# Attention stage of a decoder step: convolution operations interleaved in pairs over 39 blocks, first scores ahead of later turns, last projection stores in another order

## The chip, the cores and the metric

The kernel runs on one core of one Trainium2 chip. Its time is the device time of one execution in microseconds (us). The core has five engines that run side by side: TensorE (PE; its weight loads are listed as PEld), VectorE (DVE), ScalarE (ACT), GpSimd (POOL) and SyncE (SP, which here only issues DMAs). They are tied together by semaphores that the program counts up and waits for.

## The reference, cut to what matters

The program is one inference step of one layer for a prompt of 2048 rows and eight decode rows. The part that matters here is the first projection and the mixers:

```python
proj = h @ w_in                                   # 2048 x 1024 times 1024 x 2560
q, k, v, u_val, u_gate = jnp.split(proj, ...)
branches = [banded_dilated_branch(q, k, v, rel_bias, w, d) for w, d in ((128, 1), (512, 4), (2048, 16))]
att = combine_branches(branches)                  # 8 heads x 64, combined by softmax denominators
glu = u_val * jax.nn.sigmoid(u_gate)
cext = jnp.concatenate([conv_buf, glu], axis=1)
conv = jax.nn.silu(layernorm(causal_dwconv(cext, conv_w, conv_b), ln_g, ln_b))   # 31 taps, 512 channels
new_k, new_v = kext[:, -WIN_MAX:], vext[:, -WIN_MAX:]   # the caches, moved on by one row
new_conv = cext[:, -(CONV_W - 1):]                # the last 30 gated rows
```

A branch of the attention takes blocks of 128 queries and, for each, the keys of its own block and of the one before: scores, bias, row maximum, exponential, row sum, product with the values. Behind the mixers come the output projection, a router and 32 experts, and a final normalisation.

## The kernel before

**Projection** (`setup_and_projection`). The prompt is worked through in 16 tiles of 128 rows. For each tile TensorE makes five chunks of 512 columns (gate, value, q, k, v of `COLUMNS`); ScalarE copies q, k and v out (`qkv`, L507), and SP stores them from two buffers used in turn (`store_qkv`, L343). SP's program has a fixed order within a tile: `copy_rows` 0, q, `copy_rows` 1, k, a finished stretch of the convolution (`store_conv`, L347), `copy_rows` 2, v, `copy_rows` 3. Each `copy_rows` (L353) is a copy of a quarter of one decode row's cache, about 1 MB, from memory to memory; nothing in this stage waits for it, but it runs on the same 16 DMA engines and the same queue of SP. Behind the last tile SP issues the store of the last 30 gated rows (`new_conv_prompt`, L391) and then waits for all its stores of outputs and of q, k, v, though not for the cache copies. Then the stage ends with a barrier of all engines.

**Convolution.** Most of it is done on VectorE in the projection. What the last tile leaves over, 512, 384, 256 and 128 columns of the four channel groups c = 0 to 3, is done by VectorE in the attention stage: per group 32 operations (31 taps, added up in an even and an odd sum, and one addition of the two), 128 in all, one group after the other. Each tap waits for the tap before the last, which wrote the same sum. All groups share one buffer for the odd sum.

**Attention** (`prompt_attention`). There are 48 blocks: 0 to 15 of dilation 1, 16 to 31 of dilation 4, 32 to 47 of dilation 16. A block is *wide* when it has a block of keys before it (256 keys a query) and *narrow* otherwise (128): narrow are 0, then 16, 20, 24 and 28, and all from 32 on. The engines' programs are software pipelined over these blocks. For block n:

- PE (`round_`): the scores of n (L1215), the turned output of n-2 (L1221), the transposes of the probabilities of n-1 (L1230), the transposes of q of block n+2 (L1186) and, once DVE and ACT have copied the last probabilities out, of k of block n+2 (L1196), and the product with the values of n-1 (L1252).
- DVE (`round_`): `maxima` of n (a memset of a pause cell, L1052, then four operations for each half of the heads, L1056, and L1059), `take_probs` of n-1 (L1065 behind a wide block, L1069 behind a narrow one), a first share of the convolution, `take_columns` of n-1 (L1073, which waits for L1252), and a second share of the convolution. Twelve of the 128 operations run ahead of block 0 (`BEFORE`), then four in each round (`EACH`): two in the first share, two in the second. The last ones are in round 28.
- ACT (`round_`): copies of q and k of n+1 (`take_qk`, L1100, L1102), of the output of n-2 (L1113), of half of the probabilities of n-1 if wide (L1119), the exponentials of n (L1132), and `ahead`, which issues loads for later stages; in round 46 it waits for the stores of the convolution (`conv_out`) and loads the decode queries over the arena (L1149).
- POOL stores each block's output and statistics (L997, L995), and between the blocks of dilation 4 and those of dilation 16 the four convolution sums (L1007).
- SP loads q, k and v of coming blocks.

Ahead of the loop PE turns q and k of block 0 and then q and k of block 1, and only then comes the first `scores`. ACT copies both pairs out ahead of the exponentials of block 0.

Of the kernel before, what the change touches and what calls it, by code (L numbers as in the profile page):

```python
# [17 lines left out]
P = 128  # L18
# [10 lines left out]
TAPS = 31  # L29
# [195 lines left out]
def setup_and_projection(nc, t, dr, const, K, const_at, state):  # L225
# [7 lines left out]
    with ExitStack() as ctx:  # L233
# [84 lines left out]
        with nc.Block() as block:  # L318
            @block.sync
            def _(sp):  # L320
# [47 lines left out]
                for i in range(TILES):  # L368
                    sp.wait_ge(h_ready, i + 1)
                    if i + 1 < TILES:  # L370
                        sp.dma_start(X[:], t["x_prompt"][0, (i + 1) * P:(i + 2) * P, :]).then_inc(x_in, 16)
                    if i == 0:
                        for n in range(3):
                            store_qkv(i, n)
                        store_decode()
                        for part in range(4):
                            copy_rows(i, part)
                        continue
                    copy_rows(i, 0)
                    store_qkv(i, 0)  # L380
                    copy_rows(i, 1)
                    store_qkv(i, 1)
                    for c, stretch in finishing(i - 1):
                        store_conv(i - 1, c, stretch)
                    copy_rows(i, 2)
                    store_qkv(i, 2)
                    if i == 2:
                        store_newest()
                    copy_rows(i, 3)
                sp.wait_ge(glu_ready, TILES)  # L390
                sp.dma_start(t["new_conv_prompt"], SIG[P - TAPS + 1:P, :]).then_inc(tail_out, 16)  # L391
                sp.wait_ge(conv_out, 16 * (TILES - 1))
                sp.wait_ge(tail_out, 48)
                for signal in qkv_out:
# [393 lines left out]
def prompt_attention(nc, t, dr, const, state):  # L788
# [61 lines left out]
    def wait(engine, signal, value):  # L850

        if not (isinstance(value, int) and value <= 0):
            engine.wait_ge(signal, value)

    with ExitStack() as ctx:
# [39 lines left out]
        columns = [(window(c, TILES - 1)[0] * P, (TILES - window(c, TILES - 1)[0]) * P) for c in range(KC)]  # L895
        place_of = [KC * SPAN + sum(w for _, w in columns[0:c]) for c in range(KC + 1)]
        SUMS = [arena[:, place_of[c]:place_of[c] + columns[c][1]] for c in range(KC)]
        ODD = arena[:, place_of[KC]:place_of[KC] + SHARED * P]
        CONV = TAPS + 1
        BEFORE, EACH = 12, 4  # L900

        def at_bank(h):

# [15 lines left out]
        with nc.Block() as block:  # L919
# [69 lines left out]
            @block.gpsimd  # L989
            def _(pool):  # L990
                def store(g, b, r, first):
                    q = g.q
                    pool.wait_ge(nm_ready, g.count(0, 2, 2))
                    pool.wait_ge(exp_done, g.count(0, 2, 2))
                    pool.dma_start(dilated(dr["stat"][b], DILATIONS[b], r, first, P), ML[q][:]).then_inc(ml_out[q], 16)  # L995
                    pool.wait_ge(o_taken, g.count(0, 1, 1))
                    pool.dma_start(dilated(dr["num"][b], DILATIONS[b], r, first, P), O[q % 2][:]).then_inc(o_out[q % 2], 16)  # L997

                with pool.Fori(0, SEGMENT) as s:
                    for q in range(4):  # L1000
                        store(Round(s, q, 0), 0, 0, pool.snap(s * (4 * P) + q * P))
                with pool.Fori(SEGMENT, 2 * SEGMENT) as s:
                    for q in range(4):
                        store(Round(s, q, SEGMENT), 1, pool.snap(s - SEGMENT), q * P)
                pool.wait_ge(conv_step, KC * CONV)
                for c in range(KC):
                    pool.dma_start(dr["conv"][c * P:(c + 1) * P, columns[c][0]:], SUMS[c]).then_inc(conv_out, 16)  # L1007
                with pool.Fori(2 * SEGMENT, 3 * SEGMENT - 1) as s:
                    for q in range(4):
                        store(Round(s, q, 2 * SEGMENT), 2, pool.snap(s * 4 + (q - 8 * SEGMENT)), 0)  # L1010
                for n in range(4):
                    pool.wait_ge(ml_out[n], 16 * (BLOCKS // 4 - 1))
                for n in range(2):
                    pool.wait_ge(o_out[n], 16 * (BLOCKS // 2 - 2))
                pool.wait_ge(conv_out, 16 * KC)
                for signal in state["cache_out"]:
                    pool.wait_ge(signal, 16 * 4 * DEC)

            @block.vector
            def _(dve):  # L1020
                def convolve(first, count):

                    for x in range(first, min(first + count, KC * CONV)):
                        c, j = divmod(x, CONV)
                        w = columns[c][1]
                        even, odd = SUMS[c], ODD[:, 0:w]
                        if j == 0:
                            ins = nc.vector.tensor_scalar(even, ext[:, c, 0:w], taps[:, c, 0:1], taps[:, c, TAPS:TAPS + 1], ALU.mult, ALU.add)
                        elif j == 1:
                            wait(dve, conv_step, CONV * c)  # L1030
                            ins = nc.vector.tensor_scalar(odd, ext[:, c, 1:1 + w], taps[:, c, 1:2], None, ALU.mult)
                        elif j < TAPS:
                            out = (even, odd)[j % 2]
                            dve.wait_ge(conv_step, x - 1)
                            ins = nc.vector.scalar_tensor_tensor(out=out, in0=ext[:, c, j:j + w], scalar=taps[:, c, j:j + 1], in1=out, op0=ALU.mult, op1=ALU.add)
                        else:
                            dve.wait_ge(conv_step, x)
                            ins = nc.vector.tensor_tensor(even, even, odd, ALU.add)
                        ins.then_inc(conv_step, 1)

                convolve(0, BEFORE)

                def maxima(g):
                    b, wide = branch(g.at), keys(g.at) * P
                    ml = ML[g.q]
# [29 lines left out]
                def round_(g):  # L1075
                    maxima(g)
                    if g.at:
                        take_probs(g, 1)
                    convolve(BEFORE + EACH * g.at, EACH // 2)
                    if g.at:  # L1080
                        take_columns(g, 1)
                    convolve(BEFORE + EACH * g.at + EACH // 2, EACH // 2)
                    if g.at == 4 * SEGMENT - 1:

                        dve.wait_ge(bias_in[1], 16)
                        dve.wait_ge(bias_in[2], 16)
# [9 lines left out]
            def _(act):  # L1096
# [58 lines left out]

                def round_(g):
                    start = g.fixed and g.at < 2
                    if not (g.fixed and g.at == BLOCKS - 1):
                        take_qk(g, -1)
                    if not start:  # L1160
# [17 lines left out]
            def _(pe):  # L1178
# [77 lines left out]

                def round_(g):
                    scores(g)
                    begun = not (g.fixed and g.at < 2)
                    more = not (g.fixed and g.at + 2 >= BLOCKS)  # L1260
                    if begun:
# [34 lines left out]
                first = Round(0, 0, 0)  # L1296
                turn_q(first, 0)
                turn_k(first, 0)
                pe.wait_ge(qt_ready, 1)
                turn_q(first, -1)  # L1300
                pe.wait_ge(kt_ready, 1)
                turn_k(first, -1)
                rounds(pe, round_)
                last = Round(STEPS - 1, 3, STEPS - 1)
                pe.wait_ge(o_taken, last.count(2, 1, 1))
# [1602 lines left out]
```

## Time and profile before

| What | us |
|---|---|
| median of three runs (lowest, highest) | 2226.41 (2221.24, 2227.82) |
| the profiled execution, its own time | 2228.26 |
| span of its trace | 2226.8 |
| projection, steady part | 97 to 543 |
| attention | 543 to 893.6 |
| experts | 1200 to 2140 |

The profiled execution is 1.85 us above the median of the runs, and its span leaves 1.5 us of it outside. Times in the trace count from the span's start. A block's period is the time from its first score matmul to that of the next block.

### The profile page before, as it was taken

To read this page: it belongs to the slowest core of one execution; us is meant where nothing else is said; L and a number is where in the kernel's file an instruction comes from. 1 tells how busy PE (TensorE), PEld (TensorE's weight loads), DVE (VectorE), ACT (ScalarE), POOL (GpSimd) and SP (SyncE) were. 2 spreads that over 40 slices of the span, in tenths; PEclk is the share of its full clock that TensorE was granted. 3 is DMA by queue.
4 is the path that set the end of the run, shared out by engine and by line. 5 is a ranking of instruction groups with operands and counts; after the bars stand their busy time and mean duration, and the time that the engine had idled before them with its cause. 6 is when DMAs were issued, how large, how long until landed. Compare 5 with 4: busy or idle time off the path is not lost. (4 is left out here: it accounts for less than half of the span.)

```text
span 2226.8 us, 40762 instructions
## 1 busy us (share of the span) xinstructions
PE 1992.8 (89%) x13272; PEld 1593.8 (72%) x13273; DVE 1592.2 (72%) x3130; ACT 1050.1 (47%) x2040; POOL 538.9 (24%) x558
## 2 busy tenths in 40 slices
PE   6999999997898988659999479999899998999976
PEld 3788888886777776448888468788687876778732
DVE  2558888986888777769998558764546675648757
ACT  2312111111778888035454257654446564648623
POOL 1013444550111121214555311101100101010156
PEclk9999999998999999779999689999999999999989
DMA  8686555556546477876777179976567897769968
GB/s 255 225 290 233 205 182 187 204 181 215 192 142 221 149 253 267 282 222 202 273 255 268 53 277 397 350 290 247 193 250 250 303 326 269 268 245 378 398 230 311
DMA packets 221182, 553.18 MB, mean 248 GB/s; under 512 B 28793, under 2 KB 43473, under 8 KB 219928
## 3 DMA queue, kind: packets, MB, share of 16 engines
q1 hardware_dynamic: 174045, 431.85, 55.6%
q0 software_dynamic: 25088, 75.71, 9.4%
q10 hardware_dynamic: 21955, 44.42, 5.8%
q8 instruction: 52, 0.85, 0.2%
q14 instruction: 42, 0.34, 0.0%
HBM read 456.95 MB, written 167.56 MB: 280 GB/s over the span
## 5 line engine op out<-in xcount | busy, mean ns | idle before, releaser
L2522 DVE TENSOR_TENSOR LO<-WIDE,HI 128x2048 fp32r<-128x2048 f32 x128 | 287.0, 2284 | 86.7 <-ACT HI L2444 86.7
L620 DVE SCALAR_TENSOR_TENSOR arena<-arena,tapw 128x512 f32<-128x512 f32 (+3 forms) x435 | 266.3, 691 | 0.0
L2444 ACT CAST HI<-WIDE 128x2048 fp32r<-128x2048 f32 x128 | 238.2, 1909 | 25.7 <-PEq L205 16.1
L425 POOL TENSOR_TENSOR STATS<-STATS,K 128x1 f32<-128x1 f32 x16 | 150.0, 9377 | 300.3 <-ACT H L477 300.3
L2522 DVE TENSOR_TENSOR LO<-W2E,HI 128x2048 fp32r<-128x2048 f32 x64 | 143.8, 2289 | 91.7 <-ACT HI L2444 90.9
L1132 ACT ACTIVATE PR<-SBX,NM 128x256 f32<-128x256 f32 (+1 forms) x384 | 171.8, 456 | 1.9 <-DVE NM L1059 1.8
L752 PE MATMUL PJ<-WIN_H,HTH 128*128 128x512 f32 x640 | 161.2, 394 | 10.0 <-ACT HTH L483 10.0
L758 PE MATMUL PJ<-WIN_H,HTL 128*128 128x512 f32 x640 | 158.7, 390 | 0.0
L764 PE MATMUL PJ<-WIN_L,HTH 128*128 128x512 f32 x640 | 158.7, 390 | 0.0
L2444 ACT CAST HI<-W2E 128x2048 fp32r<-128x2048 f32 x64 | 118.8, 1904 | 59.5 <-issue 39.0
L752 PEld LDWEIGHTS PJ<-WIN_H,HTH 128*128 128x128 f32 x640 | 119.1, 189 | 38.6 <-ACT HTH L483 13.5
L507 ACT ACTIVATE arena<-PJ 128x512 f32<-128x512 f32 x48 | 28.6, 602 | 247.6 <-PE PJ L764 247.6
L758 PEld LDWEIGHTS PJ<-WIN_H,HTL 128*128 128x128 f32 x640 | 119.8, 188 | 25.6 <-issue 0.8
L764 PEld LDWEIGHTS PJ<-WIN_L,HTH 128*128 128x128 f32 x640 | 119.8, 188 | 25.5 <-issue 0.8
L2384 POOL DMA_INDIRECT XG<-h_rows,IDX x41 | 50.0, 1219 | 332.1 <-PE XP L2581 264.0
L2597 PE MATMUL YP<-HI,GH 128*128 128x512 f32 x320 | 86.1, 412 | 4.7 <-ACT GH L2482 0.4
L1056 DVE CUSTOM_DVE_ANT_0 SBX<-S,WAD 128x256 f32<-128x256 f32 (+1 forms) x256 | 87.9, 399 | 2.8 <-issue 2.7
L2482 ACT CAST GH<-GP 128x256 fp32r<-128x256 f32 x80 | 29.7, 373 | 127.3 <-PE GP L2587 124.9
L2592 PE MATMUL AE<-HI,XH 128*128 128x512 f32 x320 | 81.6, 398 | 8.8 <-issue 8.8
L1230 PE MATMUL TB<-K,PR 128*128 128x128 f32 x600 | 80.8, 278 | 8.8 <-ACT PTS L1119 8.3
L2388 POOL DMA_DIRECT2D IDX<-slot_tokens x40 | 23.1, 577 | 263.9 <-issue 239.6
L997 POOL DMA_DIRECT2D branch_rows<-O x44 | 23.8, 540 | 256.1 <-ACT O L1113 256.1
(360 smaller groups left out, 4474.7 us busy)
## 6 DMA issues: line engine op xcount, KB each, us to landing
WIDE<-in_w_expert_gate SPq DMA_DIRECT2D x64, 1024.0 KB, 8.5
WIDE<-in_w_expert_up SPq DMA_DIRECT2D x64, 1024.0 KB, 10.2
W2E<-in_w_expert_down SPq DMA_DIRECT2D x64, 1024.0 KB, 9.9
expert_rows<-YE ACTq DMA_DIRECT2D x40, 512.0 KB
expert_rows<-NOROWS POOLq DMA_DIRECT2D x11, 1536.0 KB, 11.7
X<-in_x_prompt SPq DMA_DIRECT2D x31, 512.0 KB, 7.8
WAD<-in_w_ada SPq DMA_DIRECT2D x13, 1024.0 KB, 6.8
QN<-q_rows SPq DMA_DIRECT2D x48, 256.0 KB, 3.6
```

What stands on the lines that cost most here:

```text
L425: pool.tensor_tensor(MS[:], SSQ[:], const("eps"), ALU.add).then_inc(ms_ready, 1)
L620: ins = nc.vector.scalar_tensor_tensor(out=out, in0=src, scalar=tap, in1=out, op0=ALU.mult, op1=ALU.add)
L752: nc.tensor.matmul(PJ[:, n], HTH[:, k], WH[:, n, k], start=k == 0, stop=False)
L758: nc.tensor.matmul(PJ[:, n], HTL[:, k], WH[:, n, k], start=False, stop=False)
L764: mm = nc.tensor.matmul(PJ[:, n], HTH[:, k], WL[:, n, k], start=False, stop=k == KD - 1)
L1056: nc.vector.tensor_tensor_reduce(SBX[hh][:, h, 0:wide], SP_[hh][:, at_bank(h), 0:wide], bias, 1.0, -3e38, ALU.add, ALU.max, ml[:, head:hea ...
L1132: ins = nc.scalar.activation(PR[hh][:, h, 0:w], SBX[hh][:, h, 0:w], ACT.Exp, bias=NM[:, head:head + 1], scale=1.0, accum_out=ML[g.q][:, HE ...
L1230: mm = nc.tensor.transpose(TB[u % 2][:, n], PR[head // HH][:, head % HH, k * P:(k + 1) * P], const("ident"))
L2444: nc.scalar.copy(HI[n][:, cols], raw[n][:, cols]).then_inc(hi_ready[n], 1)
L2522: nc.vector.tensor_tensor(LO[n][:, cols], raw[n][:, cols], HI[n][:, cols], ALU.subtract).then_inc(lo_ready[n], 1)
L2592: mm = nc.tensor.matmul(out, x[:, k], w[n][:, k * DEXP:(k + 1) * DEXP], start=first and k == 0, stop=last and k == KD - 1)
L2597: mm = nc.tensor.matmul(YP[:, half * 512:half * 512 + 512], g[:, k], w[2][:, k * D + half * 512:k * D + half * 512 + 512], start=first and ...
```

## The change

The diff has four parts. In the last tile of the projection, `copy_rows` 3 and the store of `new_conv_prompt` are issued ahead of the wait for v. The convolution is done in pairs of groups, 512 with 128 columns and then 384 with 256, one operation of the one and one of the other in turn, each waiting for the one four back; each group of a pair has an odd buffer of its own. In each round there are now three operations, one in the first share and two in the second, so that the last one is in round 38. POOL issues the stores of the convolution behind the stores of block 43. On PE the scores of block 0 come ahead of the turns of block 1's q and k, and on ACT the exponentials of block 0 come ahead of the copies of block 1's q and k.

```diff
@@ projection, SP
                     copy_rows(i, 2)
+                    if i == TILES - 1:
+                        copy_rows(i, 3)
+                        sp.wait_ge(glu_ready, TILES)
+                        sp.dma_start(t["new_conv_prompt"], SIG[P - TAPS + 1:P, :]).then_inc(tail_out, 16)
                     store_qkv(i, 2)
                     if i == 2:
                         store_newest()
-                    copy_rows(i, 3)
-                sp.wait_ge(glu_ready, TILES)
-                sp.dma_start(t["new_conv_prompt"], SIG[P - TAPS + 1:P, :]).then_inc(tail_out, 16)
+                    if i < TILES - 1:
+                        copy_rows(i, 3)
@@ attention, set-up
-        ODD = arena[:, place_of[KC]:place_of[KC] + SHARED * P]
+        by_width = sorted(range(KC), key=lambda c: columns[c][1])
+        PAIRS = ((by_width[3], by_width[0]), (by_width[2], by_width[1]))
-        BEFORE, EACH = 12, 4
+        BEFORE, EACH = 12, 3
@@ POOL: the block of conv_step wait and four conv stores is moved
+                with pool.Fori(2 * SEGMENT, 3 * SEGMENT - 1) as s:
+                    for q in range(4):
+                        store(Round(s, q, 2 * SEGMENT), 2, pool.snap(s * 4 + (q - 8 * SEGMENT)), 0)
                 pool.wait_ge(conv_step, KC * CONV)
                 for c in range(KC):
                     pool.dma_start(dr["conv"][c * P:(c + 1) * P, columns[c][0]:], SUMS[c]).then_inc(conv_out, 16)
-                with pool.Fori(2 * SEGMENT, 3 * SEGMENT - 1) as s:
-                    (the same loop)
@@ DVE, convolve
-                        c, j = divmod(x, CONV)
-                        w = columns[c][1]
-                        even, odd = SUMS[c], ODD[:, 0:w]
+                        n, j = x // (2 * CONV), x // 2 % CONV
+                        c, w = PAIRS[n][x % 2], columns[PAIRS[n][x % 2]][1]
+                        odd_at = place_of[KC] + (columns[PAIRS[n][0]][1] if x % 2 else 0)
+                        even, odd = SUMS[c], arena[:, odd_at:odd_at + w]
...
-                            dve.wait_ge(conv_step, x - 1)
+                            dve.wait_ge(conv_step, x - 3)
...
-                            dve.wait_ge(conv_step, x)
+                            dve.wait_ge(conv_step, x - 1)
@@ DVE, round_
-                    convolve(BEFORE + EACH * g.at, EACH // 2)
+                    convolve(BEFORE + EACH * g.at, 1)
                     if g.at:
                         take_columns(g, 1)
-                    convolve(BEFORE + EACH * g.at + EACH // 2, EACH // 2)
+                    convolve(BEFORE + EACH * g.at + 1, EACH - 1)
@@ ACT, round_
+                    if g.fixed and g.at == 0:
+                        exponentials(g)
+                        take_qk(g, -1)
+                        ahead(g.at)
+                        return
@@ PE, round_ and ahead of the loop
                     scores(g)
+                    if g.fixed and g.at == 0:
+                        turn_q(g, -1)
+                        turn_k(g, -1)
...
-                pe.wait_ge(qt_ready, 1)
-                turn_q(first, -1)
-                pe.wait_ge(kt_ready, 1)
-                turn_k(first, -1)
```

## Rows read from the trace of the kernel before

**Rows 1.** Attention: window, length, busy by engine (instructions); clock, DMA share, GB/s.

```profile
543.00:893.60 350.60, 308.04 (x3192) 255.24 (x3192) 281.98 (x1232) 273.08 (x967) 49.68 (x92) 0.98 0.63 205
```

**Rows 2.** DMA issues of SP at the projection's end: start us, us.

```profile
531.35 0.52 SPq L353 DMA_DIRECT2D out_new_v_sample<-in_cache_v  x1
535.72 0.34 SPq L343 DMA_DIRECT2D out_new_v_prompt<-arena  x1
536.66 0.60 SPq L391 DMA_DIRECT2D out_new_conv_prompt<-SIG  x1
```

**Rows 3.** Waits of SP's queue from 536 to 543.1 us.

```profile
SPq L395 <- DMA out_new_conv_prompt<-SIG: 4.3, 1, 4.3
```

**Rows 4.** Cache copy issued 98.80, just behind one of 98.08: us to landing; L343's stores.

```profile
out_new_k_sample<-in_cache_k SPq DMA_DIRECT2D x1, 8.9
...
DMA to landing us min/median/max: 2.0/2.1/13.3
```

**Rows 5.** Start of attention in order of time, all engines.

```profile
549.62 0.59 ACT L1102 COPY KT<-TB 128x512 f32<-128x512 f32 x1 [1.57 <-PE TB L1196]
552.14 2.08 PE L1215 MATMUL S<-KT,QT 64*128 64x128 f32 x16
553.42 0.29 DVE L1056 CUSTOM_DVE_ANT_0 SBX<-S,WAD 128x128 f32<-128x128 f32 x1 [2.75 <-issue]
554.59 0.40 ACT L1132 ACTIVATE PR<-SBX,NM 128x128 f32<-128x128 f32 x1 [0.46 <-DVE NM L1059]
555.06 1.06 PE L1196 MATMUL TB<-K,KN 128*128 128x128 f32 x4
556.04 2.26 PE L1215 MATMUL S<-KT,QT 64*128 64x256 f32 x16
557.69 0.56 ACT L1100 COPY QT<-XPA 128x512 f32<-128x512 f32 x1
558.25 0.42 DVE L1056 CUSTOM_DVE_ANT_0 SBX<-S,WAD 128x256 f32<-128x256 f32 x1
```

**Rows 6.** Whole blocks: window, length, L1035 busy (count), clock, DMA share, GB/s.

```profile
573.13:581.63 8.50, 2.81 (x4) 1.00 0.63 184
694.76:702.73 7.97, 1.74 (x4) 1.00 0.45 125
754.46:762.22 7.76, 1.21 (x4) 1.00 0.41 126
791.55:799.32 7.77, 0.00 (x0) 1.00 0.41 135
680.75:687.66 6.91, 1.74 (x4) 1.00 1.02 352
811.74:817.14 5.40, 0.00 (x0) 1.00 1.04 392
```

**Rows 7.** DVE behind L1073 in the blocks 16 and 32.

```profile
680.87 0.69 DVE L1073 COPY OTS<-OT 128x512 f32<-128x512 f32 x1 [1.27 <-PE OT L1252]
682.30 0.06 DVE L1052 MEMSET PAUSE<- 128x1 f32 x1
...
799.44 0.69 DVE L1073 COPY OTS<-OT 128x512 f32<-128x512 f32 x1 [2.06 <-PE OT L1252]
800.17 0.06 DVE L1052 MEMSET PAUSE<- 128x1 f32 x1
```

**Rows 8.** Block 34, DVE and PE.

```profile
811.86 0.69 DVE L1073 COPY OTS<-OT 128x512 f32<-128x512 f32 x1 [1.19 <-PE OT L1252]
815.53 0.65 PE L1196 MATMUL TB<-K,KN 128*128 128x128 f32 x4 [0.71 <-DVE PTS L1069]
```

**Rows 9.** L1007 to landing; block 43's store; the load that waits for L1007.

```profile
DMA to landing us min/median/max: 7.6/7.7/8.2
...
874.97 0.54 POOL L997 DMA_DIRECT2D branch_rows<-O  x1 [4.22 <-ACT O L1113]
...
880.45 0.35 ACTq L1149 DMA_DIRECT2D arena<-decode_rows  x1
```

More of the change, by code:

```diff
@@ L1007, in _ @@
                     pool.dma_start(dr["conv"][c * P:(c + 1) * P, columns[c][0]:], SUMS[c]).then_inc(conv_out, 16)
-                with pool.Fori(2 * SEGMENT, 3 * SEGMENT - 1) as s:
-                    for q in range(4):
-                        store(Round(s, q, 2 * SEGMENT), 2, pool.snap(s * 4 + (q - 8 * SEGMENT)), 0)
                 for n in range(4):
@@ L1029, in convolve @@
                         elif j == 1:
-                            wait(dve, conv_step, CONV * c)
+                            wait(dve, conv_step, 2 * CONV * n)
                             ins = nc.vector.tensor_scalar(odd, ext[:, c, 1:1 + w], taps[:, c, 1:2], None, ALU.mult)
```

## The prediction

> **What bounds the kernel now.** I read the table of engines by stage first, then for the attention the timeline cut into blocks, then the waits. In the attention PE is busy 308 of 350.6 us and DVE 282 [rows 1]: PE is the fullest, DVE is close behind, and the question is which of them a given block waits for. The parts of this change act in three places: the projection's end, the start of the attention and the 48 blocks.
>
> The blocks answer it [rows 6]. A wide block with no convolution takes 7.77 us. With four operations in it, two of them in the second share, it takes 7.76 where the group has 128 columns (256 in the share), 7.97 with 256 columns (512 in the share) and 8.50 with 512 columns (1024 in the share). So the second share, which stands between the copy of the output (L1073) and the next maxima, is hidden up to a point, and from there each further column costs (8.50 - 7.97) / 512 = 1.04 ns of the block's length; 7.97 lies 0.20 above 7.77, so the free part ends at about 512 - 0.20/0.00104 = 320 columns. The first share lies in time in which DVE waits for the values' products (2.06 us in a block without convolution [rows 7], against two operations of 0.7) and costs nothing. In a narrow block (5.40 us) there is no free part: L1073 starts as the values' products end, 0.73 later the maxima begin with no gap between [rows 7], and behind them PE stands 0.71 us waiting for the copy of probabilities that follows the maxima [rows 8]. It is one loop: L1073, maxima, L1069, L1196 and the values, L1073.
>
> **The change part by part.** The sum is made against the profiled execution's 2228.26 us, 1.85 above the median of 2226.41.
>
> *Convolution, wide blocks.* The second share is now always one operation of each group of a pair: 512 + 128 or 384 + 256, 640 columns, so (640 - 320) x 1.04 ns = 0.33 us above the free block. Before it was 1024 columns in rounds 0 to 4 (0.73 above), 768 in 5 to 12 (0.47), 512 in 13 to 20 (0.20), 256 in 21 to 28 (0), none later. A share delays the block behind its round. Blocks 2 to 5 (the start is reckoned below): 4 x (0.33 - 0.73) = -1.6. Blocks 6 to 13: 8 x (0.33 - 0.47) = -1.1. Blocks 14 to 21, without the narrow 16 and 20: 6 x 0.13 = +0.8. Blocks 22 to 31 without 24 and 28: 8 x 0.33 = +2.6. The narrow blocks behind wide ones (16, 20, 24, 28, 32) take 6.91 with 512 columns; I see no price for 640 there, bound it by 0 and by 128 columns x 1.04 ns = 0.13 each, and take 0.13, since in block 16 the maxima start 1.43 behind L1073's start, with no gap behind the convolution [rows 7]: +0.7. Together +1.4. That the operation waits for the one four back, not two back, gives nothing: two operations of 512 columns in a block's share follow each other at the same slope as two of 256, so no wait for the sum shows.
>
> *Convolution, narrow blocks.* Rounds 32 to 37 have a full second share of 640 columns and round 38 one operation of 256. No narrow block of before has any, so I bound it. With 512 columns the maxima start 1.43 behind L1073's start, with none 0.73 [rows 7]; 640 columns make it 1.43 + 0.13 - 0.73 = 0.83 later. If all of it enters the loop: 6 x 0.83 = 5.0, and 0.3 for round 38. If PE's wait of 0.71 took it up: 6 x 0.12 = 0.7. I take 5.3: PE's wait is not spare time, it is ended by the very chain that grows, and DVE's own gap of 1.19 [rows 8] lies ahead of L1073, where only the first share can use it (one operation, 0.7 at most, fits).
>
> *First scores earlier.* PE could start them when k of block 0 is copied, at 549.62 + 0.59 = 550.2, in place of 552.14 [rows 5]: 1.9 us earlier, and the maxima, which start 1.3 behind, and the exponentials with them. But ACT now copies q and k of block 1 behind the exponentials of block 0. These began at 554.59 and were over at 557.69, so now at 552.7 and 555.8; the two copies end near 556.9 (0.59 each, [rows 5]). PE turns q and k of block 1 in the meantime and then has nothing to do until they are copied, since the turns of block 2 need the same banks, and in its program they stand ahead of scores 1. These two turns take about 1.06 each at the low clock level [rows 5], of which the first overlaps with the second copy; scores 1 start near 558.3, not at 556.04. Before, DVE was then still in the convolution and began the maxima of block 1 at 558.25, 2.2 behind the scores; now it is free, and they start 1.3 behind, at 559.6. So what counts is later by 1.4 us. Bounds: -1.9 (the gain passes on in full) and +2.3. What is late next is scores 1; behind maxima 1 all steps are as before. The twelve operations ahead of block 0 get shorter, where DVE waited 2.75 us anyway: nothing.
>
> *Projection's end.* SP's last store is `new_conv_prompt` at 536.66, 0.60 long [rows 2], and SP waits for it for 4.3 us [rows 3], until 541.6, because a cache copy of 1 MB was issued just ahead of it. Now the v store at 535.72 is last and should land 2.1 us later if alone, at 537.8 against 541.6: -3.8. But it stands behind two copies now, issued near 531.35 and 532.0. Of two back-to-back copies the second landed 0.72 + 8.9 = 9.6 us after the first one's issue [rows 4]: here at 531.35 + 9.6 = 541.0, and the store's own packets behind that. I get 541.6, so 0, bounded by -3.8 and, for a DMA engine that runs late, +0.5.
> The Trainium skill (DMA: Bandwidth & Descriptors, section Queues, rings and completion order) says that each DMA engine takes the descriptors of one ring in ring order. By that rule the last store waits for both copies, which is my 0; by the median landing alone this part would give the 3.8.
>
> *Stores of the convolution.* POOL issues them behind the store of block 43, which it issued at 874.97 [rows 9], so four times 0.54 from about 875.6 to 877.8. They took 7.6 to 8.2 us to land before [rows 9], with loads of ACT under way; at most they land at 877.8 + 8.2 = 886.0 now. ACT's sequencer reached its wait at 880.45 [rows 9], with most of the eight exponentials (3.1 us, [rows 5]) still to run on the engine, so it has until about 884. That is 0 to 2.0 us. I take 0, since nearer to the end fewer loads are under way. The load behind the wait only moves within a stage that has 13 us to go (893.6 - 880.5).
>
> Sum: 1.4 + 5.3 + 1.4 + 0 + 0 = +8.1 us: 2236.4 for the profiled execution, 2234.5 by the median.
>
> **The rivals.**
> *Narrow blocks hide it.* PE's wait of 0.71 in each speaks for it at first sight, the closed loop against it. It takes 6 x 0.71 = 4.3 off: 2230.2.
> *The start does gain.* If scores 1 do not wait for ACT's late copies, -1.9 in place of +1.4: 2231.2.
> *Not slower: the loads set the pace of the late blocks.* In block 34 the DMA share is 1.04 at 392 GB/s [rows 6]. If it were the arrival of k and v that spaces blocks 33 to 38, the convolution would hide in them (-5.3), and the 640 KB of its stores, moved out of that stretch, would give back 640 KB / 392 GB/s = 1.7: +1.1, so 2227.5. It decides from where k lands later than PE is ready to turn it; against it, PE's wait in block 34 is ended by DVE's copy, not by a DMA.
> *More slower: late stores and the clock.* The four stores landing at 886 hold ACT for 2.0: 2236.5. And in the narrow blocks PE's wait of 0.71 in 5.40 us grows to 1.5 in 6.2. The start of the attention ran at the low level (1.2 GHz), where a set of four transposes took 1.06 us, against 0.65 in block 34 [rows 5, 8]. At that ratio PE's 4.7 us of work in a block become 7.7, 1.5 above the 6.2; two or three such blocks give 3.6: 2238.1.
> The Trainium skill (TensorE: Matmul & The Clock Gate, section HAM oscillation) warns that pauses between bursts of matmuls can throw the engine back to half its clock. That rule speaks for this rival, and by it the sum would be the 2238.1; the blocks shown all kept the full clock, block 34 with its 0.71 us of waiting among them, so I give it little.
>
> **How the numbers follow.** Forecast 0.60, narrow blocks hide it 0.13, start gains 0.08, loads set the pace 0.07, late stores or clock 0.12. A measurement of this kernel tells 0.3% (6.7 us) from no change, so slower begins at 2233.1. The forecast's own range is 2231 to 2238, from the bounds of the start (-0.9 to +2.3), the narrow-behind-wide blocks and the projection's end; three quarters of it is above 2233.1. Slower: 0.45 + 0.12 = 0.57. Faster needs several bounds at once, 0.05. The same: 0.38. Range for 8 in 10: 2228 to 2239, with the first two rivals inside and most of the fourth.
>
> **What would show it.** Blocks 33 to 38 of 6.2 us (5.4 if I am wrong there); wide blocks all of 8.1; scores 1 near 558.3 with PE idle ahead of them for 2 us; SP's wait at the projection's end as long as before, until near 541.6; L1149 within 1 us of its place relative to the exponentials of block 46. The prediction fails if the narrow blocks keep their length or if the start gives back its two microseconds.

## The result

Over 20 runs of each, the changed kernel takes 2234.28 us in the median (2226.95 to 2239.84), the kernel before 2229.05 (2221.24 to 2235.52). The ratio is 1.0021, with a 95% interval of 1.0012 to 1.0031: 2.7 to 6.9 us slower, 4.7 in the middle; the two medians lie 5.2 apart. So it is slower, measurably over 20 runs, but by less than the 0.3% at which the forecast let "slower" begin. The profiled execution took 2233.51 us with a span of 2232.0, against 2228.26 and 2226.8.

Over the whole span PE was busy 1993.5 us against 1992.8 before, DVE 1589.3 against 1592.2 and ACT 1050.9 against 1050.1; the time is not in more work.

The stretches of the attention show where it is. Of the kernel before, in this order: from the first load to the first scores of block 3; blocks 3 to 32; blocks 33 to 38; blocks 39 to 46. The columns are the window, its length, and then busy time by engine, clock, DMA share and GB/s.

```profile
543.07:573.13 30.06, 22.52 (x165) 17.70 (x165) 25.95 (x87) 17.81 (x59) 1.71 (x3) 0.72 0.71 228
573.13:806.15 233.02, 213.03 (x2235) 177.41 (x2233) 191.58 (x796) 186.06 (x626) 32.35 (x60) 1.00 0.54 170
806.15:838.76 32.61, 28.36 (x314) 23.72 (x313) 24.74 (x138) 27.30 (x115) 8.61 (x16) 1.00 1.03 362
838.76:882.22 43.46, 36.88 (x410) 30.78 (x409) 32.93 (x184) 36.55 (x151) 7.02 (x13) 1.00 0.78 257
```

And of the changed kernel:

```profile
543.40:573.28 29.88, 21.49 (x164) 16.94 (x164) 20.20 (x84) 18.14 (x61) 1.71 (x3) 0.75 0.74 234
573.28:807.55 234.27, 214.00 (x2234) 177.41 (x2232) 186.96 (x780) 185.94 (x625) 32.32 (x60) 1.00 0.53 169
807.55:844.55 37.00, 28.38 (x315) 23.72 (x313) 32.16 (x156) 27.80 (x114) 6.46 (x12) 1.00 0.99 344
844.55:887.88 43.33, 36.89 (x410) 30.78 (x409) 33.12 (x185) 36.46 (x150) 9.14 (x17) 1.00 0.72 230
```

The stage starts 0.3 us later; the start of the attention is 0.2 shorter, blocks 3 to 32 are 1.25 longer, blocks 33 to 38 4.4 longer and the rest 0.1 shorter. That makes 5.7 us, of which the span shows 5.2 at its end. PE's and ACT's work is much the same in each stretch. DVE has 7.4 us more in blocks 33 to 38, where it had no convolution before.

Single blocks of the changed kernel, as [rows 6] had them (window, length, busy time and count of the convolution's operations, clock, DMA share, GB/s): blocks 3 and 22 are wide, 28 is narrow behind a wide one, 29 wide behind a narrow one, 35 narrow, 39 the first without a full share.

```profile
573.28:581.38 8.10, 1.35 (x3) 1.00 0.59 169
723.29:731.39 8.10, 1.61 (x3) 1.00 0.42 135
770.05:777.09 7.04, 1.62 (x3) 1.00 0.46 157
777.09:784.32 7.23, 1.48 (x3) 1.00 0.44 127
819.88:826.05 6.17, 1.48 (x3) 1.00 1.05 361
844.55:850.12 5.57, 0.00 (x0) 1.00 0.63 187
```

Wide blocks behind a wide one take 8.10, less than the 8.50 of before in block 3 and more than the 7.76 of block 26; the exceptions are blocks 6 (8.46), 18 (7.89) and 19 (7.97). Narrow ones from 33 to 38 take 6.17 in place of 5.40. In time order, block 35 on DVE and PE (answering to [rows 7, 8]):

```profile
820.00 0.69 DVE L1077 COPY OTS<-OT 128x512 f32<-128x512 f32 x1 [0.66 <-PE OT L1261]
820.61 1.01 DVE L1040 SCALAR_TENSOR_TENSOR arena<-arena,tapw 128x256 f32<-128x256 f32 x2
821.56 0.06 DVE L1056 MEMSET PAUSE<- 128x1 f32 x1
...
824.44 0.65 PE L1205 MATMUL TB<-K,KN 128*128 128x128 f32 x4 [1.47 <-DVE PTS L1073]
```

The maxima start 1.56 us behind the copy of the output (L1077), 0.83 more than the 0.73 of before, and PE's wait for the copied probabilities went from 0.71 to 1.47 us. The loop that the prediction describes took the whole share in, less 0.06.

The start of the attention, which answers to [rows 5]:

```profile
549.99 0.58 ACT L1106 COPY KT<-TB 128x512 f32<-128x512 f32 x1 [2.00 <-PE TB L1205]
550.72 2.08 PE L1224 MATMUL S<-KT,QT 64*128 64x128 f32 x16 [0.77 <-ACT KT L1106]
...
553.15 0.40 ACT L1136 ACTIVATE PR<-SBX,NM 128x128 f32<-128x128 f32 x1 [1.28 <-DVE NM L1063]
...
556.25 0.56 ACT L1104 COPY QT<-XPA 128x512 f32<-128x512 f32 x1
...
556.87 0.66 PE L1195 MATMUL XPA<-K,QN 128*128 128x128 f32 x4 [2.17 <-ACT QT L1104]
...
557.93 3.27 PE L1224 MATMUL S<-KT,QT 64*128 64x256 f32 x16
...
559.55 0.42 DVE L1060 CUSTOM_DVE_ANT_0 SBX<-S,WAD 128x256 f32<-128x256 f32 x1 [3.72 <-issue]
```

Scores 0 start 1.4 us earlier. Then PE waits 2.17 us for ACT's copy of q of block 1, which stands behind eight exponentials, and scores 1 start 1.9 us later than before. The maxima of block 1 start at 559.55, where they started at 558.25. But block 2 is then shorter, and part of that is the clock. Its scores, first before and then now:

```profile
564.13 3.32 PE L1215 MATMUL S<-KT,QT 64*128 64x256 f32 x16
...
565.18 2.00 PE L1224 MATMUL S<-KT,QT 64*128 64x256 f32 x16
```

The granted clock of block 2 was 0.85 before and is 1.00 now.

The projection's end, answering to [rows 2, 3], first SP's issues, then its wait:

```profile
531.27 1.15 SPq L353 DMA_DIRECT2D out_new_v_sample<-in_cache_v  x2
532.47 0.59 SPq L389 DMA_DIRECT2D out_new_conv_prompt<-SIG  x1
535.63 0.35 SPq L343 DMA_DIRECT2D out_new_v_prompt<-arena  x1
...
SPq L398 <- DMA out_new_v_prompt<-arena: 5.9, 1, 5.9
```

The v store now stands behind two cache copies; it landed 6.4 us after its issue, at 542.0, and SP waits 5.9 us for it. Before, it was the second copy that stood behind the v store, and the store of the gated rows behind the copy:

```profile
536.10 0.52 SPq L353 DMA_DIRECT2D out_new_v_sample<-in_cache_v  x1
```

The late stores of the convolution cost nothing:

```profile
DMA to landing us min/median/max: 4.8/5.0/5.8
888.78 0.35 ACTq L1153 DMA_DIRECT2D arena<-decode_rows  x1
889.66 0.59 ACT L1117 COPY O<-XPA 128x512 f32<-128x512 f32 x1 [1.29 <-PE XPA L1230]
```

They held ACT's sequencer: it issued L1153 3.6 us behind the first exponential of block 46 (at 885.18), where L1149 had followed that exponential by 0.9 (880.45 - 879.52). But the engine's next work, at 889.66, waited 1.29 us for PE, as long as before.

### The profile page after: what moved, and what is told of

The parts are those of the page before. It is cut to its first block and busy times, and to the rows that moved or that the text cites. A ratio compares the mean times of both kernels' runs of the same rounds, so it can differ in the third digit from the quotient of the medians.

```text
span 2232.0 us, 40760 instructions
## 1 busy us (share of the span) xinstructions
PE 1993.5 (89%) x13272; PEld 1593.1 (71%) x13273; DVE 1589.3 (71%) x3130; ACT 1050.9 (47%) x2040; POOL 534.6 (24%) x558
## 5 line engine op out<-in xcount | busy, mean ns | idle before, releaser
L428 POOL TENSOR_TENSOR STATS<-STATS,K 128x1 f32<-128x1 f32 x16 | 142.7, 8918 | 307.5 <-ACT H L480 307.5
L2392 POOL DMA_INDIRECT XG<-h_rows,IDX x41 | 55.3, 1348 | 325.8 <-PE XP L2589 237.1
```

The source lines that it names most:

```text
L428: pool.tensor_tensor(MS[:], SSQ[:], const("eps"), ALU.add).then_inc(ms_ready, 1)
```

## The experiments

The theory at this point: a block's time follows from the share of the convolution that stands behind the copy of the output, not from DVE's total; the gain of the first scores is lost to ACT's order; and a store waits for the cache copies ahead of it. All kernels are the kernel before with the edits named. In each trace I read two windows, from the first load of the attention to block 3, and from block 3 to block 47 (of before: 30.06 and 309.09 us; of the changed kernel: 29.88 and 314.60). The five profiles with the convolution of before gave 308.99 to 309.18 for the second window, so that differences of some 0.2 us can be read in it, with one exception. In ten of the thirteen profiles block 38 or 39 is longer, as PE waits longer there before it can turn k. Seven of the ten put this wait down to the load of k, three to DVE's copy of the probabilities. In the kernel before it is block 39, with 5.71 us:

```profile
842.89 0.63 PE L1196 MATMUL TB<-K,KN 128*128 128x128 f32 x4 [1.00 <-DMA KN<-out_new_k_prompt]
```

In the kernels without convolution behind the copy of the output there, the longer of the two took 5.40 to 6.25 us, and it differed by up to 0.7 us between profiles with the same attention. The first window was 29.3 to 30.1 us in the three profiles with the start and the convolution of before.

**Only the convolution.**

```diff
-        BEFORE, EACH = 12, 4
+        BEFORE, EACH = 12, 3
...
-                    convolve(BEFORE + EACH * g.at, EACH // 2)
+                    convolve(BEFORE + EACH * g.at, 1)
                     if g.at:
                         take_columns(g, 1)
-                    convolve(BEFORE + EACH * g.at + EACH // 2, EACH // 2)
+                    convolve(BEFORE + EACH * g.at + 1, EACH - 1)
```

with the pairs and POOL's moved stores, all as in the change.

> Only the convolution's part of the change (pairs, three operations a round, stores behind block 43); start and projection end as before. Theory (what costs is the second share, beyond some 320 columns in a wide block and wholly in a narrow one): wide blocks 3 to 15 of 8.10 us, blocks 22 and 23 of 8.10 in place of 7.76, blocks 33 to 38 of 6.17 in place of 5.40; attention as a whole 5 to 6 us longer than in the kernel before. Rival (the start carries the change's cost): attention at most 2 us longer, and the rest of the 5.7 us is missing.

```profile
543.44:571.19 27.75, 21.05 (x164) 16.54 (x164) 20.18 (x84) 18.23 (x61) 1.70 (x3) 0.76 0.79 253
571.19:885.74 314.55, 279.19 (x2954) 231.89 (x2953) 252.24 (x1121) 250.31 (x887) 47.93 (x89) 1.00 0.60 198
```

From block 3 on this is the changed kernel to 0.05 us. The first window is 2.3 us shorter than before, because round 0 has 1.7 us of convolution ahead of the maxima of block 1 and not 2.7, and block 2 has the shorter share (and no stretch at the low clock level). So the part costs 5.5 in the blocks and gives 2.3 at the start, 3.1 together; some 0.5 of the 2.3 is the clock of block 2, which took 9.00 us in the profile of before and 8.54 to 8.57 in the four others with the convolution of before. The expected 5 to 6 is right for the blocks and misses the start.

**Only the start.**

```diff
+                    if g.fixed and g.at == 0:
+                        exponentials(g)
+                        take_qk(g, -1)
+                        ahead(g.at)
+                        return
...
                     scores(g)
+                    if g.fixed and g.at == 0:
+                        turn_q(g, -1)
+                        turn_k(g, -1)
...
-                pe.wait_ge(qt_ready, 1)
-                turn_q(first, -1)
-                pe.wait_ge(kt_ready, 1)
-                turn_k(first, -1)
```

> Only the start of the attention is changed, on PE and ACT; convolution and projection end as before. Theory: scores 0 start about 1.5 us earlier in the stage, scores 1 about 2 us later, since PE waits some 2 us for ACT's copies of q and k of block 1, which stand behind the exponentials of block 0; block 2 starts 1 to 1.5 us later. Rival (the gain of the first scores passes on): block 2 starts 1 to 2 us earlier. What the clock does in block 2 (9.00 us before) can add or take up to 1 us to either.

```profile
557.29 1.12 PE L1191 MATMUL XPA<-K,QN 128*128 128x128 f32 x4 [2.19 <-ACT QT L1100]
...
544.10:575.49 31.39, 22.47 (x165) 17.65 (x165) 25.76 (x87) 18.73 (x62) 1.71 (x3) 0.70 0.69 226
```

PE waits 2.19 us for ACT's copy, and the first window is 1.3 us longer than in the profile of before, 1.3 to 2.1 over the three profiles with the old start and the old convolution. The changed kernel against the one with the convolution alone says the same: 29.88 against 27.75, 2.1 us.

**The start on PE alone.** Against the kernel with only the start changed:

```diff
-                    if g.fixed and g.at == 0:
-                        exponentials(g)
-                        take_qk(g, -1)
-                        ahead(g.at)
-                        return
```

> As the kernel that changes only the start, but ACT copies q and k of block 1 ahead of the exponentials of block 0, as in the kernel before. Theory (ACT's order is what holds scores 1): PE's wait of about 2 us goes, scores 1 start within 0.5 us of their place in the kernel before, the exponentials of block 0 too. Rival (PE's order alone costs it): scores 1 stay about 2 us late.

```profile
557.90 2.00 PE L1215 MATMUL S<-KT,QT 64*128 64x256 f32 x16
...
545.18:574.23 29.05, 20.53 (x164) 16.41 (x164) 25.80 (x87) 18.49 (x61) 1.71 (x3) 0.79 0.75 243
```

PE's wait is gone: scores 1 start 12.7 us behind the stage's start, against 13.0 before and 14.5 in the change. The first window is 29.05 us, not longer than before (29.3 to 30.1). ACT's order is what costs; PE's alone brings nothing that can be told here. One thing was expected wrongly: the exponentials of block 0 came 13.1 us behind the stage's start, 1.6 later than before, since they now stand behind the late copies and behind the load of their table (1.28 us), which followed the copies. It did not reach the blocks behind.

**Only the projection's end**, as in the change:

```diff
                     copy_rows(i, 2)
+                    if i == TILES - 1:
+                        copy_rows(i, 3)
+                        sp.wait_ge(glu_ready, TILES)
+                        sp.dma_start(t["new_conv_prompt"], SIG[P - TAPS + 1:P, :]).then_inc(tail_out, 16)
                     store_qkv(i, 2)
...
-                    copy_rows(i, 3)
-                sp.wait_ge(glu_ready, TILES)
-                sp.dma_start(t["new_conv_prompt"], SIG[P - TAPS + 1:P, :]).then_inc(tail_out, 16)
+                    if i < TILES - 1:
+                        copy_rows(i, 3)
```

> Only the order of SP's last issues in the projection is changed. Theory (the last store waits behind two cache copies): v lands 5.5 to 6.5 us after its issue and the attention starts within 0.5 us of its place before. Rival (the copy moved ahead takes its wait away): v lands 2 to 3 us after its issue and the attention starts 2.5 to 4 us earlier.

```profile
SPq L398 <- DMA out_new_v_prompt<-arena: 6.8, 1, 6.8
```

The attention starts 8.6 us behind the issue of v (545.78 - 537.18), against 7.35 before (543.07 - 535.72) and 7.8 in the changed kernel. The theory's sizes were too small here: v landed 7.2 us after its issue. The rival is out. But what this part costs can't be told from one profile: of the eight other profiles with the old order seven have 7.36 to 7.56 us from v to the attention, and one (the start on PE alone) has 8.48. The two profiles with the new order, at 7.8 and 8.6, are not clear of that.

**The last copy left behind.**

```diff
+                    if i == TILES - 1:
+                        sp.wait_ge(glu_ready, TILES)
+                        sp.dma_start(t["new_conv_prompt"], SIG[P - TAPS + 1:P, :]).then_inc(tail_out, 16)
                     copy_rows(i, 2)
                     store_qkv(i, 2)
...
                     copy_rows(i, 3)
-                sp.wait_ge(glu_ready, TILES)
-                sp.dma_start(t["new_conv_prompt"], SIG[P - TAPS + 1:P, :]).then_inc(tail_out, 16)
```

> Convolution and start as before. In the last tile of the projection the store of the last gated rows is issued ahead of cache copy 2, and copy 3 stays behind the store of v, where nothing waits for it. Theory (a store waits for the copies issued ahead of it on its queue): v is the last store that is waited for and has one copy ahead of it; it lands 3 to 4 us after its issue, and the attention starts 1.5 to 2.5 us earlier than before. Rival (the copy left behind delays the attention's first loads by as much): the barrier is earlier, but scores 0 start where they did, within 0.5 us.

```profile
SPq L396 <- DMA out_new_v_prompt<-arena: 1.4, 1, 1.4
```

v was issued at 536.72 and the attention started at 540.49: 3.8 us in place of 7.35. Block 3 starts 33.8 us behind the issue of v (570.54 - 536.72) against 37.4 (573.13 - 535.72), so the gain of 3.6 us reached the blocks. It is more than expected, since v landed 2.3 us after its issue and not 3 to 4: cache copy 2 landed at 538.5 and v at 539.0. The copy that still ran did delay the attention's first loads of q (5.1 us to landing against 3.2), but the first scores came 9.5 us behind the stage's start, within the 8.8 to 9.7 of the kernels with the old order here and at the start. As block 2 was 0.4 shorter than in the profile of before, by the clock, some 0.4 us taken back can't be excluded from these two profiles alone; the kernel with both parts, below, has block 3 at 31.4 us behind v, against 35.1 and 35.4 without this part.

**Pairs, four operations a round, two and two.** Against the kernel with only the convolution changed:

```diff
-        BEFORE, EACH = 12, 3
+        BEFORE, EACH = 12, 4
...
-                    convolve(BEFORE + EACH * g.at, 1)
+                    convolve(BEFORE + EACH * g.at, 2)
...
-                    convolve(BEFORE + EACH * g.at + 1, EACH - 1)
+                    convolve(BEFORE + EACH * g.at + 2, 2)
```

> Pairs of 512+128 and 384+256 as in the change, but four operations a round, two in each share, so that round 28 is the last; start and projection end as before. Theory (second share): wide blocks up to 29 of 8.10 us, blocks 33 to 38 of 5.40 as before; attention within 1 us of the kernel before (-1.6 -1.1 +0.8 +2.0 +0.5 = +0.6, less up to 0.8 at the start where the round has 1280 columns and not 2048). Rival (the total of DVE's work in the stage sets it, wherever it stands): the same as with three operations a round, 5 to 6 us longer than before.

```profile
571.71:881.32 309.61, 278.90 (x2955) 231.90 (x2953) 252.62 (x1118) 250.12 (x887) 48.14 (x89) 1.00 0.62 201
723.29:731.39 8.10, 7.52 (x80) 6.17 (x78) 6.89 (x28) 6.44 (x21) 1.08 (x2) 1.00 0.39 129
```

The wide blocks are as long as in the change, and the second window is 4.9 us shorter than with three a round. That is the price of the rounds 29 to 38, not of the pairs; the total of DVE's convolution is the same in both.

**Pairs, all four in the first share.** Against the kernel just above:

```diff
-                    convolve(BEFORE + EACH * g.at, 2)
+                    convolve(BEFORE + EACH * g.at, 4)
                     if g.at:
                         take_columns(g, 1)
-                    convolve(BEFORE + EACH * g.at + 2, 2)
```

> As the kernel with four operations a round in pairs, but all four in the first share (1280 columns, about 1.9 us) and none in the second. Theory (the second share is what costs, and the first is free up to the 2.06 us that DVE waits for the values): wide blocks of 7.76 us throughout; the wide blocks behind a narrow one (17, 21, 25, 29), where that wait is only about 1.2 us, up to 0.35 longer; attention 7 to 8 us shorter than in the kernel before, ratio near 0.9967. Rival (the total of DVE's work): no difference from two and two. Second rival (the first share of 1.9 us makes the copy of the output late, as much as it gains): wide blocks of 8.0 to 8.1.

```profile
571.29:874.03 302.74, 277.31 (x2955) 231.92 (x2953) 254.93 (x1116) 249.53 (x888) 47.93 (x89) 1.00 0.63 206
```

Median 2218.16 us, ratio to before 0.9957 (0.9944 to 0.9970). Same operations, same total, other side of one copy: 6.9 us less in the blocks than with two and two. The rivals are out. The wide blocks behind a narrow one took 6.89 as if there were no convolution, where up to 0.35 more was expected.

**The change's three a round, all in the first share**, with one profile first and eleven runs after it. Against the kernel with only the convolution changed:

```diff
-                    convolve(BEFORE + EACH * g.at, 1)
+                    convolve(BEFORE + EACH * g.at, 3)
                     if g.at:
                         take_columns(g, 1)
-                    convolve(BEFORE + EACH * g.at + 1, EACH - 1)
```

> The change's three operations a round over 39 blocks, but all three in the first share; start and projection end as before. Theory: wide blocks of 7.76; narrow blocks 33 to 38, where DVE waits 1.19 us for the values, take 5.4 where the three operations are 128+512+128 columns (about 1.2 us) and 5.7 to 5.8 where they are 512+128+512 (1.6 us); attention 6 to 7 us shorter than before. Rival (any convolution in a narrow block costs its length): blocks 33 to 38 of 6.6 to 7.0.

> The kernel with three operations in pairs, all in the first share, timed against the kernel before on the same chip. Theory (second share and nothing else): blocks 3 to 47 shorter by 7.7 us and blocks 0 to 2 by 2, so 9.7 us, ratio 0.9956. Rival (the gain is lost behind the attention): a ratio of 0.998 or more.

```profile
810.83 1.00 DVE L1037 SCALAR_TENSOR_TENSOR arena<-arena,tapw 128x384 f32<-128x384 f32 x2
811.76 0.68 DVE L1074 COPY OTS<-OT 128x512 f32<-128x512 f32 x1
812.44 0.06 DVE L1053 MEMSET PAUSE<- 128x1 f32 x1
...
569.63:871.50 301.87, 277.19 (x2955) 231.94 (x2953) 255.73 (x1119) 249.76 (x888) 48.14 (x89) 1.00 0.64 207
```

These lines are from the timed kernel. It took 2218.69 us, ratio 0.9952 (0.9938 to 0.9966). The second window is 301.36 and 301.87 in the two profiles; the difference is block 38, one of the two named above (5.40 and 5.93). So convolution in the narrow blocks is no fault as such: in the first share it costs nothing there (5.40 to 5.43 us a block in the first of the two profiles), in the second it costs 0.77 a block. The expectation named the wrong widths: these rounds have the groups of 384 and 256 columns.

**The kernel before, all four in the first share**, groups one after the other.

```diff
-                    convolve(BEFORE + EACH * g.at, EACH // 2)
+                    convolve(BEFORE + EACH * g.at, EACH)
                     if g.at:
                         take_columns(g, 1)
-                    convolve(BEFORE + EACH * g.at + EACH // 2, EACH // 2)
```

> The kernel before, with one edit: all four operations of a round in the first share, one group after the other as before (2048 columns a round in rounds 0 to 4, 1536 in 5 to 12, 1024, then 512). Theory (the first share is free up to the wait of about 2.06 us, whatever its order): from block 6 on all wide blocks of 7.76; blocks 3 to 5 of about 8.0, where four operations of 512 columns (2.7 us) pass the wait by 0.6; blocks 3 to 47 in about 303 us, against 309.1 before and 302.7 with pairs. Rival (the pairs are what makes the first share hide): blocks 3 to 13 as long as before, 8.24 to 8.51.

```profile
575.21 0.68 DVE L1073 COPY OTS<-OT 128x512 f32<-128x512 f32 x1
575.85 0.06 DVE L1052 MEMSET PAUSE<- 128x1 f32 x1
...
580.25 2.73 DVE L1035 SCALAR_TENSOR_TENSOR arena<-arena,tapw 128x512 f32<-128x512 f32 x4
...
574.59:877.07 302.48, 277.38 (x2954) 231.93 (x2952) 250.69 (x1118) 249.61 (x888) 47.94 (x89) 1.00 0.63 207
```

302.48 us against 302.74, as good as with pairs (less what blocks 38 and 39 take over 5.40, both are 301.9): the pairing gives nothing in these blocks once the share is placed right. Ahead of block 3 it does: this kernel's first window is 30.00 us, those of the kernels with pairs and the old start are 27.4 to 28.0, since the pairs leave fewer columns for the first rounds. Expected were blocks 3 to 5 of 8.0; they took 7.68 to 7.92. Four operations of 512 columns (2.73 us) make the copy of the output 0.5 us later (0.62 behind the block's first scores in place of 0.12), and the maxima still start when the scores are there. The room ahead of the maxima, which the second share has from the other side, can be used from this side too.

**First share and projection's end together**: the edits of the kernel with three in the first share and of the one with the last copy left behind.

> Two parts that each did well alone, put together: pairs with all three operations in the first share, and in the last tile of the projection the gated rows' store ahead of cache copy 2 with copy 3 left behind the v store. Start of the attention as in the kernel before. Theory (they act in different places and add up): blocks 3 to 47 in about 301.4 us against 309.1, blocks 0 to 2 some 2 us shorter, and the stage starts about 3 us sooner behind the v store: 12 to 13 us less than the kernel before, ratio 0.9942 to 0.9947. Rival (the earlier start meets the last cache copy, and the attention's first loads take it back): 9 to 10 us less, ratio 0.9955 to 0.996, as the first share alone.

```profile
SPq L396 <- DMA out_new_v_prompt<-arena: 1.6, 1, 1.6
...
540.21:567.63 27.42, 20.40 (x164) 16.22 (x164) 21.15 (x86) 17.81 (x59) 1.71 (x3) 0.78 0.78 249
567.63:869.65 302.02, 277.18 (x2955) 231.90 (x2953) 255.71 (x1119) 249.73 (x888) 48.12 (x89) 1.00 0.64 206
```

2214.27 us against 2229.36, ratio 0.9930 (0.9916 to 0.9944): 12.5 to 18.7 us less than the kernel before. The traces account for 9.7 (2.6 at the start, 7.1 in the blocks) and 3.4 at the projection's end (540.21 - 536.22 = 4.0 in place of 7.35), 13.1 us. This beats both kernels.

## Why the prediction was right and wrong

The direction was right, and the time lies in the range; the size was too high, 8.1 us forecast and 4.7 measured, with the interval's upper end at 6.9. That the measured median, 2234.28, is all but the forecast 2234.5 is luck: the kernel before came out at 2229.05 over 20 runs, 2.6 above the three-run median that I started from, and this made up for most of what the sum had too much. And "slower by over 0.3%", the likeliest outcome at 0.57, is not what came: 0.21% lies inside the band to which I gave 0.38.

- *Wide blocks.* Forecast +1.4, of which -0.4 lies in block 2. Block 22 took 8.10, as said. Blocks 3 to 32 came to +1.25, where the same terms make 1.8. The narrow blocks behind wide ones were 0.11 to 0.20 longer, 0.76 together, at the end that I had taken (0.7). What is missing lies in blocks 15 to 21: above all 18 and 19 (7.89 and 7.97), where the short first operations of the second pair stand ahead, and block 15, which had already been 8.11 before. The stall that left block 19 and came in block 6 (last section) cancels. The kernel with two and two bears the price out apart from the narrow blocks: +0.5 from block 3 on, where its terms, less block 2's -0.4, make +1.0.
- *Narrow blocks.* The mechanism is shown, the size was over by 0.6 of 5.0: 0.83 us of delay became 0.77 of a block's time, and block 33 had been 5.59, not 5.40, before, so it grew by 0.57 only. Instead of 5.0 the six made 4.4. The operation of round 38 was put at 0.3; it costs 0.17 against a block of 5.40, but the wait for k in this block, which had made it 5.71, is gone, so block 39 is 5.57 now and the term came to -0.1. The sum had no term for that load. The rival that PE's wait takes the share in, and the one that loads set the pace, are out; the clock stayed at its full level in all six blocks.
- *Start.* This is the term that failed most. I set +1.4 for it, and with block 2's share -0.4, +1.0 to block 3; measured is -0.2. The chain that I followed step by step came nearly as said: PE waited 2.17 us, scores 1 started at 557.93 for a forecast 558.3, and maxima 1 at 559.55 for 559.6; counted from the stage's start that is 1.0 later than before, for 1.4. The step that failed is the one behind it, "behind maxima 1 all steps are as before". From maxima 1 to block 3 it took 14.88 us before and takes 13.73 now, 1.15 less, of which I had counted 0.4 for block 2's share. The other 0.75 is PE's clock: in the profile of before the values ahead of block 2 took 1.41 us and its scores 3.32, now 1.09 and 2.00 at the full clock. Some 0.5 of it is not the change's doing, since block 2 took 9.00 in the profile of before and 8.54 to 8.57 in the four others with the same convolution. Taken part by part, the convolution alone gives 2.3 us at the start and the late ACT copies take 1.3 to 2.1.
- *Projection's end.* Forecast 0 within -3.8 and +0.5, measured +0.4 in the change and +1.2 alone, where the old order itself spreads from 7.35 to 8.48 us. Right in kind; the size is not settled by two profiles.
- *Stores of the convolution.* They landed in 4.8 to 5.8 us, at 881 to 883 in old times; 0, as taken. The sign that I had named for it failed, though: L1149 should have kept its place to within 1 us and came 2.7 us later among the exponentials. Nothing hung on it there.
- *The range.* It names -0.9 as the lower bound of the start, where the working has -1.9.

The sum by traces is 0.3 - 0.2 + 1.25 + 4.4 - 0.1 = 5.7 for a forecast 8.1. Of the 2.4 between them the start is 1.2, the narrow blocks 0.6, round 38 0.4 and the wide blocks from 3 on 0.5, less 0.3 at the projection's end. At the projection's end SP waited 4.3 to 6.8 us with the last 1 MB copy ahead of the store that it waits for, and 1.4 to 1.6 with it behind. The ring rule of the Trainium skill (DMA: Bandwidth & Descriptors, Queues, rings and completion order) agrees with that at each of the three orders tried. In the narrow blocks PE waited 1.47 us in 6.17 for a copy and kept a granted clock of 1.00. The warning of the Trainium skill on the clock (TensorE: Matmul & The Clock Gate, HAM oscillation) did not come true there.

## What to carry to other kernels

Work that fills an engine's gaps costs by where it stands, not by its length: put it where the engine waits for another, not between the arrival of an input and the result that the others wait for. Here the same operations were free on one side of a copy, and on the other cost 0.34 us in a wide block and 0.77 in a narrow one. Spreading such work thinner does not help if it then stands, in more blocks, where there is no slack; and moving an issue ahead of another needs a look at what stands on the queue, since a bulk copy that nobody waits for delays every store behind it.

## What the runs showed of the hardware

DVE stands still for 0.29 us now and then with nothing in the profile that ends its wait, and one of the places depends on the program. In the kernel before it is block 19:

```profile
706.22 0.06 DVE L1052 MEMSET PAUSE<- 128x1 f32 x1 [0.29 <-issue]
```

and in the changed one block 6:

```profile
601.20 0.06 DVE L1056 MEMSET PAUSE<- 128x1 f32 x1 [0.29 <-issue]
```

Such a block is about 0.35 us longer (8.32 and 8.46). All kernels with three operations a round have it in block 6, those with four in block 19 (8.32, 8.45 or 8.11 there, for 7.97, 8.11 or 7.76). The same idle time stands in block 43 of every kernel (5.76 for 5.40). I did not find its cause. With everything in the first share, three a round are ahead of four by 0.5 us once blocks 38 and 39 are left aside (301.3 against 301.9 in the second window). The stalls of blocks 6 and 19 cancel in this. The difference is block 15, 7.76 with three and 8.12 with four, and block 33, 5.40 with three and 5.59 with four; why these two are longer stays open as well.

The first window of the attention varies by up to 0.7 us between profiles with the same program there; one profile can't tell changes of that size at a stage's start. In the kernels with the old start the first scores come 8.8 to 9.7 us behind the first load, all at a granted clock of 0.50, and block 2 took 9.00 us at a granted clock of 0.85 and 8.54 to 8.57 at 0.89 to 1.00.
